# Holding two weight splits, the second row gather and the weight loads from chunk 8 on behind the first row gather of a mixture-of-experts kernel

### What is the reference?

```python
logits = (x2 @ w_router + b_router).astype(jnp.float32)
top_val, top_idx = lax.top_k(logits, TOP_K)
gate = jax.nn.softmax(top_val, axis=-1)
...                                     # tokens sorted by expert into blocks of 128 rows
xb = x_pad[row_tok].reshape(n_blocks, MOE_BLOCK, D)

def expert_block(args):
    xblk, e = args
    gu = xblk @ w_gate_up[e] + b_gate_up[e]
    g, up = gu[..., :D_FF], gu[..., D_FF:]
    g = jnp.minimum(g, SWIGLU_LIMIT)
    up = jnp.clip(up, -SWIGLU_LIMIT, SWIGLU_LIMIT)
    hdn = (up + 1.0) * (g * jax.nn.sigmoid(SWIGLU_ALPHA * g))
    return hdn @ w_down[e] + b_down[e]

yb = lax.map(expert_block, (xb, block_e)).reshape(P, D)
yb = yb * row_w[:, None].astype(yb.dtype)
return jax.ops.segment_sum(yb, row_tok, num_segments=N + 1)[:N]
```

### Which lines change?

```diff
@@ sync engine, load()
             def load(c0, it, src, a):
+                if c0 == RING:
+                    sp.wait_ge(s_xg[0], 16)
                 if c0 >= RING:
                     sp.wait_ge(s_lo, c0 - RING + 1 + PER_LOOP * it)
@@ gpsimd, gather()
                 g.sem_inc(s_issued, 1)
+                if n0 == 1:
+                    g.wait_ge(s_xg[0], 16)
                 g.indirect_dma_start(row_buf[b][:, :], None, normed_dram[:, :],
                                      bass.IndirectOffsetOnAxis(ap=idx_cur[b][:, 0:1], axis=0),
-                                     bounds_check=T - 1, oob_is_err=False).then_inc(s_xg[b], 16)
+                                     bounds_check=T - 1, oob_is_err=False,
+                                     **({"engine_sem": s_begun} if n0 == 0 else {})).then_inc(s_xg[b], 16)
@@ vector engine
             select(0, 0)
+            dve.wait_ge(s_begun, 1)
             for c in range(EARLY, PARTS):
                 low_part(c, 0)
```

More of the change, by code:

```diff
@@ L248, in hybrid_moe_step @@
         s_issued = sem("s_issued")
+        s_begun = sem("s_begun")
         s_chain = sem("s_chain")
```

### What did one profiled run look like?

One profiled execution on the slowest core, in us unless ns is written; L12 is line 12 of the kernel. 1 busy time (PEld: TensorE's weight loads), 2 busy tenths in 40 slices (PEclk: granted clock), 3 DMA queues, 4 the chain that ended last, 5 costly groups with the idle time before them and its releaser, 6 DMA issues.

```text
span 1507.5 us, 18258 instructions
## 1 busy us (share of the span) xinstructions
PE 1401.6 (93%) x6212; PEld 1101.4 (73%) x6212; DVE 1271.1 (84%) x1012; ACT 917.0 (61%) x651; POOL 122.6 (8%) x95
## 2 busy tenths in 40 slices
PE   6999994799999999999999999999999999999960
PEld 5775452678888888888888888888888888888840
DVE  2789856679999999989899899898998998989938
ACT  3002342557777777777777777777777777777722
POOL 1000001000000011110000000000000000000000
PEclk9999996899999999999999999999999999999985
DMA  9302116568999999999999999999999999999718
GB/s 313 88 28 88 26 42 256 208 263 350 353 354 370 360 363 359 363 358 357 360 358 354 363 364 358 358 357 362 356 359 360 363 361 357 360 366 363 291 47 297
DMA packets 100783, 452.73 MB, mean 300 GB/s; under 512 B 13114, under 2 KB 25946, under 8 KB 66763
## 3 DMA queue, kind: packets, MB, share of 16 engines
q1 hardware_dynamic: 89120, 426.39, 73.3%
q0 software_dynamic: 9776, 19.70, 3.5%
q10 hardware_dynamic: 1867, 6.38, 1.2%
HBM read 446.30 MB, written 22.33 MB: 311 GB/s over the span
## 4 chain that ended last, share of the span: by engine, by line
PE 91%; DVE 3%; issue 2%; DMA 2%; ACT 1%; SPq 0%; ACTq 0%; DVEq 0%; POOLq 0%
PE ps L1163 70%; PE ps L1008 6%; PE ps L1035 5%; PE ps L1173 2%; PE ps L1148 2%; PE ps L1156 2%; DVE h L943 2%; PE ps L1190 1%; PE ps L975 1%; DMA row_bufs<-normed_rows_dram,idx_cur 1%; DMA h<-in_x_sample_dram 1%; PE ps L1098 1%; PE ps L1061 1%; DMA ring<-choice_rows_dram 0%; DVE h L933 0%
## 5 line engine op out<-in xcount | busy, mean ns | idle before, releaser
L752 DVE TENSOR_TENSOR w_lo<-ring_more,w_hi 128x2048 fp32r<-128x2048 f32 x192 | 435.6, 2287 | 66.2 <-ACT w_hi L506 66.2
L752 DVE TENSOR_TENSOR w_lo<-ring,w_hi 128x2048 fp32r<-128x2048 f32 x192 | 435.7, 2287 | 54.4 <-ACT w_hi L506 54.4
L506 ACT ACTIVATE w_hi<-ring_more 128x2048 fp32r<-128x2048 f32 x192 | 364.5, 1915 | 131.7 <-PE ps L1163 131.4
L506 ACT ACTIVATE w_hi<-ring 128x2048 fp32r<-128x2048 f32 x192 | 364.7, 1915 | 119.3 <-PE ps L1163 119.3
L1163 PE MATMUL ps<-w_hi,x_hi 128*128 128x512 f32 x1024 | 279.9, 395 | 2.4 <-DVE x_lo L875 2.4
L1163 PE MATMUL ps<-w_lo,x_hi 128*128 128x512 f32 x1024 | 275.6, 391 | 0.0
L1163 PE MATMUL ps<-w_hi,x_lo 128*128 128x512 f32 x1024 | 275.1, 391 | 0.0
L1163 PEld LDWEIGHTS ps<-w_hi,x_hi 128*128 128x128 f32 x1024 | 191.2, 189 | 52.6 <-issue 11.7
L1163 PEld LDWEIGHTS ps<-w_lo,x_hi 128*128 128x128 f32 x1024 | 193.4, 189 | 40.7
L1163 PEld LDWEIGHTS ps<-w_hi,x_lo 128*128 128x128 f32 x1024 | 193.3, 189 | 40.3
L1163 PE MATMUL ps<-w_hi,h_hi 128*128 128x512 f32 x512 | 162.9, 399 | 2.1 <-DVE w_lo L752 2.1
(11 more groups left out here) (209 smaller groups left out, 975.9 us busy)
## 6 DMA issues: line engine op xcount, KB each, us to landing
ring<-in_w_gate_up_dram SPq DMA_DIRECT2D x128, 1024.0 KB, 7.3
ring_more<-in_w_gate_up_dram SPq DMA_DIRECT2D x128, 1024.0 KB, 7.1
ring<-in_w_down_dram SPq DMA_DIRECT2D x64, 1024.0 KB, 6.0
ring_more<-in_w_down_dram SPq DMA_DIRECT2D x64, 1024.0 KB, 6.6
ring<-choice_rows_dram SPq DMA_DIRECT2D x8, 1024.0 KB, 7.6
ring<-in_w_in_dram SPq DMA_DIRECT2D x12, 512.0 KB, 7.3
wout<-in_w_out_dram SPq DMA_DIRECT2D x1, 4096.0 KB, 15.8
h<-in_x_prompt_dram SPq DMA_DIRECT2D x4, 512.0 KB, 4.7
```

Source lines behind the costliest of these rows:

```text
L506: act.activation(out=w_hi[:, c0 % PARTS, :], in_=raw(c0), func=ACT.Copy).then_inc(s_hi, 1)
L752: dve.tensor_tensor(w_lo[:, c0 % PARTS, :], raw(c0), w_hi[:, c0 % PARTS, :].bitcast(F32), ALU.subtract).then_inc(s_lo, 1)
```

### How long did it take before?

| | |
|---|---|
| median of 3 runs | 1507.84 us (1507.74 to 1509.51) |
| profiled execution | 1509.59 us, span 1507.5 us |
| TensorE (PE) busy | 1401.6 us, 93% of the span |
| VectorE (DVE) busy | 1271.1 us, 84% |
| ScalarE (ACT) busy | 917.0 us, 61% |
| GpSimd (POOL) busy | 122.6 us, 8% |
| HBM over the span | 311 GB/s |
| PE's share of the chain that ended last | 91% |

### What was expected?

The prediction took TensorE to wait for the first row gather, then to stay busy to the end; rows 6.4 us sooner gave 1507.8 - 6.4 = 1501.4 us, range 1499.4 to 1504.2 us.

### Did it help?

New time over old: 0.9958, so close to no change.

The changed kernel takes 1502.16 us (median of 7 runs, 1501.21 to 1503.63), the kernel before 1507.84 us (median of 7, 1507.17 to 1509.51): a ratio of 0.9958, 95% interval 0.9948 to 0.9968, or 4.8 to 7.8 us less. The forecast was 1501.4 us, in a range of 1499.4 to 1504.2 us.

The account below looks back on a forecast made before the run.

Parts of the forecast that it names:

- GpSimd cannot issue while the splits run: First row gather: GpSimd cannot write descriptors during VectorE's splits; with the change, done about 1.0 us after 253.62 us.
- a cost of the first use: Rival for GpSimd's 4.50 us: first-use cost, not VectorE's hold, would keep only part of the gain; no chance given.
- The rows would come 4.2 us after the gather's start: First gather: with no load or second gather beside it, rows land at 257.8 instead of 264.2 us, 6.4 us sooner.
- The wait on the loads and the second gather as part of the gain: Two 1 MB weight loads, released by the splits at 254.99 us, add traffic beside the first gather; no separate size.
- The held splits and the late loads stay off the path: Splits run about 254.7 to 259.2 us, before x_lo at 260.9; chunks 8 to 11 arrive by 270 us, TensorE still busy.
- From there TensorE is busy all the time, at full clock.: After the first block's start, TensorE never idles, with DMA at 0.92, so the whole 6.4 us reaches the end.
- The way to a slower kernel: New semaphore fires only with the landing: gather still 264.2 us, x_lo 1.4 us later, about 1511 us; slower chance 0.03.

### Why was the prediction right, and where it was not?

The forecast was 1501.4 us, and 1502.16 us was measured, against 1507.84 us before. The main cause of the gain: two `tensor_tensor` splits on VectorE (2.28 us each), run ahead of the first row gather, for which TensorE was waiting, held up GpSimd's issue of it by 3.41 us. By releasing loads they also brought traffic beside it, which, with that of the second gather, cost 2.83 us more. With VectorE's wait alone, and the loads and the second gather free as before, the kernel took 1500.71 us against 1507.3 us, a ratio of 0.9959 against 0.9958 with the whole change.

- **GpSimd cannot issue while the splits run.** The forecast read this from the gather's issue ending 0.96 us behind them, where it could have been a cost of the first use. Right for an issue that begins while a split runs: GpSimd's time in the first gather fell from 4.50 to 1.09 us with no split beside it, was 2.30 us with one, and stayed 4.50 us when only the loads and the second gather were held back and the splits ran early. A first-use cost would have stayed with no split beside the gather too. The Trainium skill, on the page SBUF — State Buffer under Who interferes with whom, says that a VectorE instruction with two SBUF inputs contends with a GpSimd instruction that reads SBUF, while a `tensor_reduce` does not contend. The traces agree, with 4.50 us beside two-input splits and 1.09 us beside two sums of the same length, though the sums also write far less (one element per partition, where a split writes 2048). The same passage reports a probe in which `tensor_tensor` did not stall a DMA of GpSimd. This gather, whose indices lie in SBUF, was stalled by it, and here the measurement decides. Whether it is the reading of the indices that waits, or the writing of descriptors, as the forecast had it, was not tried.
- **The rows would come 4.2 us after the gather's start.** Right: 4.31 us, and VectorE's step x_lo began 3.06 us behind TensorE's first use of the rows, as before. From the gather's start to the first product the trace shows 8.70 us in place of 14.94, a gain of 6.24 us where 6.4 was forecast. The medians of the whole kernel differ by 5.7 us, and their interval, 4.8 to 7.8 us, does not tell these apart.
- **The wait on the loads and the second gather as part of the gain.** The forecast named two causes that stretch the gather, VectorE's hold and the traffic of the loads, and did not ask whether the second survives once the first is gone. It does not. The traffic is worth 2.92 us of that stretch where the splits run early (12.02 us with only the loads and the second gather held back, 14.94 before). Where the splits are held it is worth nothing (8.66 us without those waits, 8.70 with): in the run without them the held splits released the loads of chunks 10 and 11 only at 257.04 us, and the rows had landed by 257.9 us. The sum came out right since both parts were in it once. Whether the loads or the second gather made up the 2.92 us was not tried.
- **The held splits and the late loads stay off the path.** Right: the splits ended 1.8 us before x_lo began, and ScalarE took up chunk 8 at 278.62 us after a wait for TensorE, not for the load.
- **"From there TensorE is busy all the time, at full clock."** This step failed. The first products ran at 1.2 GHz in both kernels, and 2.4 GHz came 3.7 us after the first product in the changed kernel and 6.0 us after it in the kernel before, so that the first block's 96 gate and up products took 23.79 in place of 24.87 us. TensorE then idled for another 6.04 us in both, and the next block's 96 products took 23.53 in place of 24.09 us, again with a part at half clock. So the profiled pair differs by 7.4 us (1509.59 to 1502.16), more than the 5.7 us between the medians: 6.24 us from the stretch and 1.64 us from the clock in these two blocks, less the 0.57 us by which the gather began later in the changed kernel's profile, come to 7.31 us.
- **The way to a slower kernel**, the new semaphore firing only with the landing, did not come: VectorE started 0.04 us after GpSimd's end, 3.2 us before the rows landed. Of the price of about 1511 us that the forecast set on it, 1.4 us were worked out from rows; the rest, for the late loads, was not.

### What carries over to other kernels?

Where a short GpSimd DMA stands on the critical path, look at what VectorE runs beside it: an issue that takes several times the median of its kind and ends a fixed time behind a VectorE instruction is being held, and moving that instruction behind the issue costs nothing as long as it has slack (here the splits were done 1.8 us before VectorE was needed again). Before a second wait is added against contention, look whether the first already removes what it guards against: here two of the three waits added nothing that was measured. And VectorE need not stand idle meanwhile: two reductions with one SBUF input, together as long as the splits (4.46 us), did not hold the issue in the one run that had them.

### What did the runs show of the hardware that was not expected?

- The clock's rise fell differently in each kernel's profile, and not in the order of TensorE's idle time before the block. The 96 products of the first gate and up took 24.87 us after 9.27 us of idling in the kernel before, 24.22 after 6.35 with only the loads and the second gather held back, 24.90 after 4.08 with one of the two splits run ahead of the gather, 24.18 after 3.00 with only the splits held, 23.79 after 3.03 with the whole change, and 23.98 after 2.97 with the two sums run ahead of the gather. So up to 1.1 us of the difference between two single profiles here (23.79 to 24.90) is the clock. The Trainium skill, on the page TensorE: Matmul & The Clock Gate, Part 1, says that the slow start of one and the same kernel differs from run to run. These rows fit that, but with one profile of each kernel they cannot tell a run's own variation from an effect of the edit.
- The hold is not confined to the first gather, and it depends on which instruction begins first. The rows are from the steady stretch of the kernel before, in the columns of its timeline (start us, us, engine, line, operation):

```profile
380.76 2.27 DVE L752 TENSOR_TENSOR w_lo<-ring,w_hi 128x2048 fp32r<-128x2048 f32 x1
...
381.44 2.49 POOL L414 DMA_INDIRECT choice_rows_dram<-y_sb,row_cur  x1 [32.75 <-issue]
...
382.96 1.21 DVE L880 SCALAR_TENSOR_TENSOR h_lo<-ps,h_hi 128x1024 fp32r<-128x1024 f32 x1
...
384.23 1.01 POOL L405 DMA_INDIRECT row_bufs<-normed_rows_dram,idx_cur  x1 [0.30 <-issue]
...
384.62 2.29 DVE L752 TENSOR_TENSOR w_lo<-ring_more,w_hi 128x2048 fp32r<-128x2048 f32 x1 [0.45 <-ACT w_hi L506]
```

  The scatter of a block's results (L414), begun while a split ran, took 2.49 us and ended 0.90 us behind it. The gather that began 0.39 us ahead of the next split took 1.01 us, and that split 2.29 us, no longer than others. The last 0.90 us of the scatter fell beside `h_lo`, a step of VectorE that reads one input from PSUM and one from SBUF and writes SBUF; the scatter at 1442.57 us, begun 0.07 us ahead of such an `h_lo` and with no split beside it, took 1.01 us. That speaks for the splits' two SBUF inputs, and against VectorE's writing, as what holds GpSimd, but no run isolates it. TensorE was busy for all of this stretch, so the held scatters cost nothing there.
- Between two splits back to back GpSimd mostly did not get in. The first gather of the kernel before waited for both, as did the second gather when the two sums ran ahead of the first (3.80 us on GpSimd). But with only the splits held, the second gather began 0.27 us into the first split and ended at 257.91 us, less than 1 us behind it, while the second was running. What decides this is open.
